# Gate row through device memory, and part of the last group's value tiles ahead of the last transposition of v

### What is the reference?

```python
ada = silu(c) @ w_ada + b_ada                     # (1, 3072)
shift, scale, gate = split(ada, 3)                # gate: one row of 1024
h = LN(x) * (1 + scale) + shift
proj = h @ w_in
# 4 heads of differential attention (groups 0 to 3), 8 heads of forgetting
# attention, two by two (groups 4 to 7); each: softmax(q k^T + bias) @ v, times silu(g)
y = concat(ya * silu(ag), yb * silu(bg)) @ w_out
x = LN(ALPHA * x + gate * y) * ln_g + ln_b
```

### Which lines change?

The gate row is no longer spread by TensorE and ScalarE. Once `gate_col` is whole (group 4), SyncE stores it to a row in device memory, and behind the loads of `ln_g` and `ln_b`, once V chunk 3 of the last group is projected, it loads that row into all 128 partitions of `gate_b`. The host lays out the gate's weights and bias so that partition p of `gate_col` holds columns 8p to 8p+7. VectorE waits for five transfers (80) in place of four and for the gate row. Value tiles 0 to 7 of the last group stand ahead of `turn_v(g, 3)`. ScalarE does the last six exponentials ahead of `take_v(g, 3)` and one split of an output weight behind it, and VectorE does one split of an output weight ahead of its copy of chunk 3.

```diff
--- before.py
+++ after.py
@@ -118,7 +118,7 @@
         uses.append(("DN", g, 0))
         if g == 0:
             uses.append(("CS", 0, 0))
-    return uses + [("GA", 0, 0), ("GA", 0, 1)]
+    return uses
 
 
 JOBS, MISC = projection_jobs(), misc_uses()
@@ -167,7 +167,7 @@
 
 
 def build(nc, x, x_own, columns, early_cols, w_blocks, w_out, rel_bias, w_ada, w_gate, ln_g, ln_b, consts,
-          selectors, out):
+          selectors, out, gate_scratch):
     ctx = ExitStack()
     with ctx:
         def sb(name, shape, dt=F32):
@@ -333,7 +333,7 @@
         yt_hi_done = sem("yt_hi_done")
         yt_ready_p = sem("yt_ready_p")
         yt_ready_d = sem("yt_ready_d")
-        gate_row = sem("gate_row")
+        gate_out = sem("gate_out")
         out_done = sem("out_done")
         end_var = sem("end_var")
         end_ln = sem("end_ln")
@@ -478,7 +478,7 @@
 
             kind, a, b = MISC[n]
             return {"ZT": (z_ready, b + 1), "VT": (v_ready, NC * a + b + 1), "T": (max_read, a + 1), "CS": (cs_read, 1),
-                    "SS": (ss_read, a + 1), "DN": (dn_read, a + 1), "GA": (gate_row, b + 1),
+                    "SS": (ss_read, a + 1), "DN": (dn_read, a + 1),
                     "GC": (gate_cols, a + 1)}[kind]
 
         SUMS = NTT
@@ -554,7 +554,11 @@
                 load_gate(n + 4)
                 load_block(4 * g + 7)
                 load_block(4 * g + 8)
-            for b in range(21, 4 * GROUPS):
+            for b in range(21, 25):
+                load_block(b)
+            sp.wait_ge(gate_cols, 2)
+            sp.dma_start(gate_scratch.rearrange("(p j) -> p j", p=P), gate_col[:, :]).then_inc(gate_out, 16)
+            for b in range(25, 4 * GROUPS):
                 load_block(b)
 
             def load_wo(n):
@@ -571,6 +575,9 @@
                 sp.dma_start(x_own_sb[rt], halves(x_own[rt * P:(rt + 1) * P, :])).then_inc(rows_in, 16)
             for dst, row in ((gain_b, ln_g), (bias_b, ln_b)):
                 sp.dma_start(dst, halves(row.partition_broadcast(P))).then_inc(rows_in, 16)
+            sp.wait_ge(gate_out, 16)
+            sp.wait_ge(proj_done, job("V", GROUPS - 1, NC - 1) + 1)
+            sp.dma_start(gate_b, gate_scratch.partition_broadcast(P)).then_inc(rows_in, 16)
             for rt in range(2):
                 for hf in range(2):
                     sp.wait_ge(z_done[rt], hf + 1)
@@ -863,16 +870,12 @@
             take_v(g, 2)
             exponentials(g, range(2, 10))
             split_wo_hi(HALF)
+            exponentials(g, range(10, NTT))
+            take_v(g, 3)
             split_wo_hi(HALF + 1)
-            take_v(g, 3)
-            exponentials(g, range(10, NTT))
             split_wo_hi(HALF + 2)
             split_wo_hi(HALF + 3)
             split_y_hi(GROUPS - 1)
-            for hf in range(2):
-                u = use("GA", 0, hf)
-                act.wait_ge(misc_done, u + 1)
-                act.activation(gate_b[:, hf * CH:(hf + 1) * CH], misc[u % 2][:, :], ACT.Copy).then_inc(gate_row, 1)
             for rt in range(2):
                 act.wait_ge(end_var, rt + 1)
                 act.activation(newton[:, 0:1], mean_var[:, rt, 1:2], ACT.Ln, bias=eps[:, 0:1]).then_inc(end_ln, 1)
@@ -1280,15 +1283,14 @@
             take_v(g, 2)
             subtract_max(g, range(11, NTT))
             split_wo_lo(HALF - 1)
+            split_wo_lo(HALF)
             take_v(g, 3)
-            split_wo_lo(HALF)
             split_wo_lo(HALF + 1)
             silu_gate(g)
             split_wo_lo(HALF + 2)
             finish_group(g)
             split_y_lo(GROUPS - 1)
-            dve.wait_ge(rows_in, 64)
-            dve.wait_ge(gate_row, 2)
+            dve.wait_ge(rows_in, 80)
 
             def residual(rt, hf):
                 banks = proj if rt == 0 else st
@@ -1631,26 +1633,18 @@
             project("V", g, 2, between=maxima)
             turn_v(g, 1)
             project("V", g, 3, between=lambda k: turn_v(g, 2) if k == 4 else None)
+            for t in range(NTT // 2):
+                values(g, t)
             turn_v(g, 3)
-            for t in range(NTT):
+            for t in range(NTT // 2, NTT):
                 values(g, t)
             spread_sum(g)
             for n in range(len(JOBS) - 2, len(JOBS)):
                 pe.wait_ge(*job_read(n))
 
-            def gate_rows(hf):
-                dst = take_misc(use("GA", 0, hf))
-                pe.wait_ge(gate_cols, hf + 1)
-                for j in range(TPC):
-                    at = hf * TPC + j
-                    ins = pe.matmul(dst[:, j * P:(j + 1) * P], gate_col[:, at:at + 1].to_broadcast([P, P]), ident, start=True, stop=True)
-                ins.then_inc(misc_done, 1)
-
             for y in range(GROUPS - 1):
                 for hf in range(2):
                     out_half(0, y, hf)
-            for hf in range(2):
-                gate_rows(hf)
             for hf in range(2):
                 out_half(0, GROUPS - 1, hf)
 
@@ -1680,10 +1674,10 @@
     everywhere = [np.broadcast_to(a[name][0], (P, a[name].shape[-1])) for name in ("lam_q1", "lam_k1", "lam_q2", "lam_k2")]
     w_bf = w_in[:, 2 * HALF_COLS:N_IN].reshape(KT, P, B_HEADS).transpose(1, 0, 2).reshape(P, KT * B_HEADS)
     columns = [a["c"][0].reshape(KT, P).T, b_ada[0:2 * DM].reshape(2 * KT, P).T, np.broadcast_to(a["b_forget"][0], (P, B_HEADS)),
-               a["diff_norm_g"][0].reshape(P, 1), b_ada[2 * DM:3 * DM].reshape(KT, P).T]
+               a["diff_norm_g"][0].reshape(P, 1), b_ada[2 * DM:3 * DM].reshape(P, KT)]
     shared = {"columns": np.concatenate(columns, 1), "early": np.concatenate([w_bf] + everywhere, 1), "w_blocks": blocks,
               "w_out": a["w_out"][0], "rel_bias": a["rel_bias"], "w_ada": ada.reshape(2, KT, P, 2, CH),
-              "w_gate": w_ada[:, 2 * DM:3 * DM].reshape(KT, P, DM), "ln_g": a["ln_g"][0],
+              "w_gate": w_ada[:, 2 * DM:3 * DM].reshape(KT, P, P, KT).transpose(0, 1, 3, 2).reshape(KT, P, DM), "ln_g": a["ln_g"][0],
               "ln_b": a["ln_b"][0]}
     maps = []
     for core in range(CORES):
@@ -1698,6 +1692,7 @@
     maps = [{f"in_{n}": np.ascontiguousarray(m[n]) for n in order} for m in maps]
     args = [nc.dram_tensor(f"in_{n}", maps[0][f"in_{n}"].shape, F32, kind="ExternalInput").ap() for n in order]
     args.append(nc.dram_tensor("out_rows", (NQ, DM), F32, kind="ExternalOutput").ap())
+    args.append(nc.dram_tensor("gate_scratch", (DM,), F32, kind="Internal").ap())
     build(nc, *args)
     r = run_bass_kernel_spmd(nc, maps, core_ids=list(range(CORES)))
 
```

### What did one profiled run look like?

How to read it: one execution, slowest core, us unless ns; L and a number is a source line. 1 busy time by engine, 2 the same in 40 slices (tenths; PEclk the granted TensorE clock), 3 DMA queues, 4 the chain that set the end, 5 groups by cost and what they waited for, 6 DMA issues and landing times.

```text
span 661.4 us, 9221 instructions; the slowest of 8 cores (652.7 to 661.4 us)
## 1 busy us (share of the span) xinstructions
PE 621.1 (94%) x3248; PEld 498.2 (75%) x3248; DVE 409.4 (62%) x958; ACT 251.7 (38%) x579; POOL 186.7 (28%) x202
## 2 busy tenths in 40 slices
PE   0777999999999999999999999999999999999994
PEld 0255767888778887888788878887888788878783
DVE  4688964569567865776568766615641564154857
ACT  1435774360145114421442155314531453057600
POOL 0114674061015301440126002600270027015800
PEclk9986999999999899999999999999989998999897
DMA  7998002020201202030203020102010202007601
GB/s 240 333 331 259 1 1 64 1 73 8 62 18 55 58 22 74 23 90 17 80 17 96 17 64 1 64 1 63 1 65 1 63 1 65 1 32 196 187 1 63
DMA packets 20270, 46.54 MB, mean 70 GB/s; under 512 B 1920, under 2 KB 6272, under 8 KB 20224
## 3 DMA queue, kind: packets, MB, share of 16 engines
q1 hardware_dynamic: 20224, 45.95, 22.9%
HBM read 44.90 MB, written 1.05 MB: 69 GB/s over the span
## 4 chain that ended last, share of the span: by engine, by line
PE 85%; DVE 6%; DMA 3%; ACT 2%; issue 2%; SPq 1%; POOL 0%; DVEq 0%; ACTq 0%
PE proj L1423 20%; PE proj L1425 19%; PE proj L1424 19%; PE st L1493 9%; DMA w_ada_sb<-in_w_ada 3%; PE po L1537 3%; PE po L1531 3%; PE misc L1516 2%; DVE k_t L971 1%; PE po L1509 1%; DVE h_hi L929 1%; PE st L1353 1%; SPq L512 1%; DVE stats L897 1%; PE misc L1544 1%
## 5 line engine op out<-in xcount | busy, mean ns | idle before, releaser
L1423 PE MATMUL proj<-h_hi,w_hi 128*128 128x512 f32 (+1 forms) x608 | 269.0, 442 | 0.0
L1425 PE MATMUL proj<-h_hi,w_lo 128*128 128x512 f32 (+1 forms) x608 | 227.8, 375 | 0.0
L1424 PE MATMUL proj<-h_lo,w_hi 128*128 128x512 f32 (+1 forms) x608 | 227.8, 375 | 0.0
L1423 PEld LDWEIGHTS proj<-h_hi,w_hi 128*128 128x128 f32 x608 | 117.2, 193 | 22.6 <-issue 8.7
L1424 PEld LDWEIGHTS proj<-h_lo,w_hi 128*128 128x128 f32 x608 | 117.4, 193 | 21.4 <-issue 7.5
L1425 PEld LDWEIGHTS proj<-h_hi,w_lo 128*128 128x128 f32 x608 | 116.7, 192 | 20.7
L595 POOL TENSOR_TENSOR w_lo<-w_raw,w_hi 128x512 fp32r<-128x512 f32 x32 | 40.5, 1286 | 258.8 <-ACT w_hi L672 258.8
L633 POOL TENSOR_TENSOR acc_den<-scores,acc_den 128x448 f32<-128x448 f32 (+6 forms) x104 | 81.9, 787 | 15.2 <-POOL acc_den L633 0.4
L1493 PE MATMUL st<-q_pad,k_t 128*128 128x512 f32 (+15 forms) x256 | 81.3, 399 | 2.0 <-ACT scores L734 1.4
L696 ACT ACTIVATE k_t<-proj 128x512 f32<-128x512 f32 x32 | 19.1, 597 | 147.3 <-PE proj L1425 143.9
L743 ACT ACTIVATE scores<-scores 128x512 f32<-128x512 f32 (+15 forms) x128 | 44.7, 421 | 41.0 <-DVE scores L1131 40.0
(11 more groups left out here) (204 smaller groups left out, 767.0 us busy)
## 6 DMA issues: line engine op xcount, KB each, us to landing
w_raw<-in_w_blocks SPq DMA_DIRECT2D x32, 512.0 KB, 4.4
w_ada_sb<-in_w_ada SPq DMA_DIRECT2D x16, 512.0 KB, 16.7
early_hi<-in_x SPq DMA_DIRECT2D x8, 512.0 KB, 12.9
y_t<-in_w_gate SPq DMA_DIRECT2D x16, 256.0 KB, 3.1
late_lo<-in_x SPq DMA_DIRECT2D x4, 512.0 KB, 11.2
late_hi<-in_w_out SPq DMA_DIRECT2D x4, 512.0 KB, 7.6
late_lo<-in_w_out SPq DMA_DIRECT2D x4, 512.0 KB, 6.7
y_t<-in_x SPq DMA_DIRECT2D x2, 512.0 KB, 18.5
```

What stands on the lines that cost most here:

```text
L1423: pe.matmul(out_ap, w_hi[:, hi_slot(b), k, :], hi, start=(k == 0), stop=False)
L1424: pe.matmul(out_ap, w_hi[:, hi_slot(b), k, :], lo, start=False, stop=False)
L1425: ins = pe.matmul(out_ap, w_lo[:, b % 3, k, :], hi, start=False, stop=(k == KT - 1))
```

### How long did it take before?

| What | Before |
| --- | --- |
| Median of 3 runs (all) | 656.55 us (655.88 to 657.05) |
| Profiled execution's own time | 663.15 us |
| Its span (slowest core) | 661.4 us |
| Spans and clocks of cores 0 to 3 | 657.6 to 661.4 us, 0.958 to 0.968 |
| Spans and clocks of cores 4 to 7 | 652.7 to 653.5 us, 0.978 to 0.983 |
| Busy: TensorE, VectorE, ScalarE, GpSimd | 94%, 62%, 38%, 28% |
| Chain that ended last | PE 85%, DVE 6%, DMA 3%, ACT 2% |
| Granted clock 613.0 to 621.4 us (V chunks 2 and 3) | 0.81 |
| Granted clock 628.9 to 652.8 us (output projection) | 1.00 |
| Last output-projection matmul to the end of the span | 652.7 to 661.4 us |

### What did the forecast say?

TensorE was taken to bound the kernel from the last V chunk to the output projection's end. Idle 0.74 plus gate 1.78 gave 2.5 us, perhaps 0.1 to 0.2 more: 656.55 - 2.65 = 653.9 us, range 652.8 to 655.2.

### What happened to the run time?

Change in run time: -0.34%.

| What | Before | After |
| --- | --- | --- |
| Median, measured side by side | 656.55 us | 654.41 us |
| Ratio (95% interval) | | 0.9966 (0.9956 to 0.9977) |
| The same two kernels, a second time | 655.51 us | 654.12 us, 0.9978 (0.9968 to 0.9987) |
| Profiled execution's own time | 663.15 us | 654.41 us |
| Its span (slowest core) | 661.4 us, core 1 | 652.6 us, core 0 |

The kernel became faster by 0.34% and, in the second comparison, by 0.22%: its medians fell by 2.1 and 1.4 us. The profile before is of a disturbed execution, in which cores 0 to 3 ran at a lower clock, so its span, its TensorE busy time and its slowest core are not compared with those after; its cores 4 to 7 are.

The account below looks back on a forecast made before the run.

Parts of the forecast that it names:

- this term: Spreading of the gate row on TensorE, in the stretch from the last V chunk to the output projection's end: 1.78 us goes whole.
- the idle 0.74 us goes: TensorE's pause before transposing chunk 3, during ScalarE's copy: value tiles 0 to 7 fill it, saving 0.74 us.
- the 0.1 to 0.2 us for a transposition that no longer starts from a standstill: At the transposition of chunk 3 on TensorE: perhaps 0.1 to 0.2 us more gain beyond the 2.5 us sum.
- The terms said to stay hidden: VectorE's copy of chunk 3 over 2 us later, last y some 1.3 us later, and the gate row's load: no time added.
- little over a microsecond of slack: At VectorE's last y, ready 5.9 us early before, handed on 1.3 us later and wanted 2.5 us sooner: slack left.
- the 13.6 us taken from the load of `ln_b`: Gate row's load, starting near 621.4 us: at 13.6 us it lands near 635 us, wanted by VectorE near 638.6 us.
- VectorE's lead of 1.1 us at the last half: At the last half of the output rows: VectorE stays 1.1 us ahead, as both move together.
- The strongest way to slower: Clock stays at 0.81 through the 23.9 us output projection without idle moment and narrow matmuls: 5.6 us added, about 659.4 us.
- The sign: Whole kernel: chances 0.85 for faster by over 0.2%, 0.11 for within 0.2%, 0.04 for slower by over 0.2%.
- the larger term: The gate row's spreading, taken off TensorE's path between the last V chunk and the output projection's end: 1.78 us.

### Why was the prediction right, and where it missed?

**The main cause of the gain is the gate row's matmuls, taken off TensorE.** They stood in the middle of a stretch that TensorE bounds, as eight small matmuls of 1.78 us together. With the gate row through device memory and every order as before the kernel took 654.05 us beside 655.83 us (ratio 0.9975, 0.9963 to 0.9987). The stretch from the end of V chunk 3 to the start of VectorE's last residual shrank from 31.68 to 29.87 us, by 1.8 us, on cores whose granted clock was 1.00 there (called full clock below). The prediction had this term right in place and size.

**The step that failed is the other term, "the idle 0.74 us goes".** The forecast took TensorE's pause before the last transposition of v off the total once eight value tiles stand ahead of it. The change of order alone gave nothing: 656.27 us beside 655.83 us, ratio 1.0007 (0.9998 to 1.0015). The idle moment went, as forecast, but TensorE then stood longer at its next wait. The matmuls that spread the denominators need a sum that GpSimd forms, and on cores at full clock TensorE already waited 0.5 us for it. Coming sooner, it waited 1.1 us. Device time was 2.1 and 1.4 us below that of before in two comparisons; 2.65 us were forecast. At full clock the stretch shrank by 1.6 us: 1.8 from the gate, less 0.2 from the order.

Two things make up the loss of 0.2 us by the order. First, TensorE gained less than forecast. It reached the sum's matmuls 5.13 us after V chunk 3 in place of 5.56, so 0.43 us earlier and not 0.74 us and 0.1 to 0.2 more. It did start its next work 0.86 us sooner (0.09 us after V chunk 3 in place of 0.95), but the value matmuls, from their first start to the sum's matmuls and without the transposition and the wait, take 4.45 us in two pieces (2.86 + 1.59) where they took 4.06 us in one. Some 0.2 us of that is a new pause in front of tile 12, the first that needs VectorE's copy of chunk 3: its first matmul started 0.24 us after the one ahead of it where that was 0.06 us before, and 0.15 us after the end of the copy. The other 0.2 us were not isolated. Of the 0.1 to 0.2 us for a transposition that no longer starts from a standstill the rows show at most 0.08 us: the start gained 0.86 us where the idle moment was 0.78 us, and the transposition itself, from its start to the next matmul, took 0.59 us where it had taken 0.55 us.

Second, the sum itself ended 6.12 us after V chunk 3 where it had ended after 5.91 us. In both kernels GpSimd's last addition ran beside a VectorE split of an output weight and ended 0.65 us after that split. The split ended 0.2 us later, as VectorE's copy of chunk 3 had moved ahead of it and waited 0.23 us for the transposition.

**That the wait, and not something else, takes the gain was tested from both sides.** With the sum's matmuls behind the first share of the output projection the wait is gone, and then the order of the value tiles is worth 0.44 us of the stretch (29.53 us with the order of before, 29.09 us with the new one). With only VectorE's split put back behind its copy of the last chunk, GpSimd's last two additions fell from 1.67 and 1.84 us to 0.87 and 0.80 us, the wait vanished, and the stretch fell to 28.8 us from 30.1 us. The device time, 653.60 us, points the same way (ratio to the kernel before 0.9965 where the changed kernel beside it had 0.9978), but the intervals overlap. GpSimd's pace was set by VectorE's splits, subtractions with both operands in SBUF: the two engines took turns. In the changed kernel an addition of 384 elements that began 0.1 us before a split took 1.02 us, no longer per element than one beside an idle VectorE, and that split took 1.98 us; a split with no addition beside it took 1.22 us. The last addition began just after a split and took 1.84 us where it took 0.80 us alone. This agrees with the Trainium skill, "SBUF — State Buffer", section "Who interferes with whom": a VectorE instruction with two SBUF inputs contends with a GpSimd instruction that reads SBUF, the ports that they share are an exclusive lock, and the order of issue decides which of the two waits.

**Why it was missed.** The rows were read from the slowest core, core 1, which had the clock at 0.81 during V chunks 2 and 3. There GpSimd's sum ended 2.2 us after V chunk 3, as the projections of V took longer there, and TensorE asked for it only after 5.9 us; so the chain of core 1 shows no GpSimd in this stretch. Cores 4 to 7 of the same profile, at 1.00, show the chain running over GpSimd's additions, the last of which ended 5.9 us after V chunk 3, just before the sum's matmuls. The forecast never asked what else the sum's matmuls wait for.

**The terms said to stay hidden did.** VectorE handed on the last y 13.6 us after V chunk 3 where it had been 13.4 us (forecast: 1.3 us later). It copied chunk 3 some 2 us later, as forecast, but did the same instructions in another order and stood idle for only 0.24 us of that time, which is the whole delay. After the last y VectorE idled 5.0 us until the first half of the output rows, where it had been 6.8 us. The forecast's "little over a microsecond of slack" does not follow from its own terms, which leave 2.1 us (5.9 - 1.3 - 2.5). The gate row's load took 5.0 to 7.3 us from issue to landing, not the 13.6 us taken from the load of `ln_b`, which stood behind others, and was in place over 10 us before its use. VectorE's lead of 1.1 us at the last half stayed at 1.1 us.

**The strongest way to slower, a clock that stays at 0.81 through the output projection for want of a pause, did not happen.** In the first profile of the changed kernel six cores had 0.81 until 4 to 14 us after V chunk 3, and four of them took 0.4 to 0.7 us longer over the stretch than those at 1.00. But the clock had fallen 0.8 to 2.9 us before V chunk 3 ended, ahead of the first moved value tile, and it rose again while TensorE was busy without a pause. In a second profile of the same kernel, and with the order alone, no core had it there. At 0.81 matmuls of 512 columns started 0.26 us apart, where they start 0.23 us apart at 1.00. The Trainium skill, "TensorE: Matmul & The Clock Gate", section "Seeing it yourself", tells of a peak-current limiter that takes a die to 13/16 of the clock once several of its cores run dense matmuls, and holds it while the load lasts. The level agrees, 0.81. That it is held does not: TensorE was busy for 93% of the changed kernel's span, and the mean granted clock over a core's span was 0.975 to 0.984 in every profile with the gate row through device memory. Here the measurement decides.

**The number.** 653.9 us was forecast and 654.41 us measured, inside 652.8 to 655.2 us. The sign and the larger term were right; a third of the forecast sum was not there. That the number fell into the range owes something to the width of the range and to the scatter of the runs: in the second comparison the gain was 1.4 us, about half of the forecast.

### What carries over to other kernels?

Before counting an idle moment as a gain, list every wait between it and the end of the stretch, and read it on a core at full clock: the next wait often belongs to an engine that is only just on time. A move of work on one engine should also be read for what it runs beside: GpSimd's additions took twice as long where a VectorE subtraction had begun before them. Work that is simply removed from the engine that bounds the stretch, as the gate row's matmuls were, comes through whole.

### What did the runs show of the hardware?

- GpSimd's addition of 128x288 took 803 ns with VectorE idle and 1842 ns beside a VectorE subtraction with both operands in SBUF that had begun just before it; 128x320 took 868 and 1667 ns. Additions of 448 and 416 elements, beside VectorE instructions with one operand in PSUM, took 1153 and 1092 ns, no more per element than the free ones.
- A slower TensorE gave the shorter stretch: the two cores that had 0.81 for the shortest time reached the last residual 29.4 to 29.5 us after V chunk 3, those at 1.00 throughout after 30.1 us. VectorE had to wait over 1 us for their transposition, GpSimd's last addition fell into that wait and took 0.80 us, and the sum was ready before TensorE asked for it, on core 5 by 0.7 us. The stretch leaves out what V chunk 3 itself took longer.
- A 4 KB row read from device memory into 128 partitions (512 KB) took 5.0 to 7.3 us where it was issued last, and 11.3 and 13.3 us for the two rows issued ahead of it on core 0.
